# Attention steps reordered: transposition two steps back, values four back; in layer 1 two scores inside V's projection

**Profiler page.** The page is one execution under the profiler, slowest core; times in us unless marked ns, Lnnn a source line. Parts: engine busy times, 40 slices in busy tenths (PEclk is TensorE's granted clock), DMA queues, the critical chain, the costliest instruction groups (busy, mean ns, idle before and its releaser), DMA issues. The chain is left out here.

```text
span 2557.6 us, 32589 instructions
## 1 busy us (share of the span) xinstructions
PE 2344.2 (92%) x12520; PEld 1976.7 (77%) x12520; DVE 1431.1 (56%) x1973; ACT 1218.1 (48%) x1791; POOL 284.9 (11%) x225
## 2 busy tenths in 40 slices
PE   7987888889999999999998888888787999999997
PEld 2736777777699999989957778788676888888786
DVE  1245555554334443333344555545527999999897
ACT  2324445443243432323244444444336777777776
POOL 0002323331000000000002222222100000000000
PEclk9998888889999999999998988888888999999999
DMA  8052000003132432433241110012009999999997
GB/s 339 25 197 83 9 6 3 0 26 124 74 124 102 155 130 109 173 148 148 99 162 40 39 39 39 39 39 89 1 25 372 357 355 381 375 364 367 375 363 263
DMA packets 41431, 393.82 MB, mean 154 GB/s; under 512 B 5424, under 2 KB 5680, under 8 KB 11952
## 3 DMA queue, kind: packets, MB, share of 16 engines
q1 hardware_dynamic: 37696, 378.91, 38.2%
q0 software_dynamic: 3600, 13.11, 2.0%
HBM read 381.52 MB, written 11.53 MB: 154 GB/s over the span
## 5 line engine op out<-in xcount | busy, mean ns | idle before, releaser
L590 DVE TENSOR_TENSOR w_lo<-raw,w_hi 128x1024 fp32r<-128x1024 f32 (+1 forms) x181 | 211.0, 1171 | 364.1 <-ACT w_hi L585 364.1
L1964 DVE TENSOR_TENSOR w_lo<-raw,w_hi 128x1024 fp32r<-128x1024 f32 x302 | 362.2, 1222 | 27.7 <-ACT w_hi L1581 18.6
L585 ACT ACTIVATE w_hi<-raw 128x1024 fp32r<-128x1024 f32 (+2 forms) x202 | 200.5, 998 | 340.6 <-PE ps L402 325.0
L1581 ACT ACTIVATE w_hi<-raw 128x1024 fp32r<-128x1024 f32 x302 | 319.0, 1060 | 72.5 <-PE ps L402 54.3
L891 POOL TENSOR_TENSOR p<-p,rinv 128x768 f32<-128x768 f32 (+2 forms) x136 | 158.5, 1165 | 1256.9 <-DVE rinv L879 1256.9
L402 PE MATMUL ps<-xm_hi,w_hi 128*128 128x384 f32 x704 | 238.6, 339 | 0.3 <-issue 0.3
L402 PE MATMUL ps<-xm_hi,w_lo 128*128 128x384 f32 x704 | 235.4, 334 | 0.0
L402 PE MATMUL ps<-xm_lo,w_hi 128*128 128x384 f32 x704 | 235.3, 334 | 0.0
L402 PE MATMUL ps<-w_hi,xq_hi 128*128 128x512 f32 (+1 forms) x576 | 223.5, 388 | 1.4 <-DVE xq_lo L1956 1.4
L402 PE MATMUL ps<-w_hi,xq_lo 128*128 128x512 f32 (+1 forms) x576 | 215.8, 375 | 0.0
L402 PE MATMUL ps<-w_lo,xq_hi 128*128 128x512 f32 (+1 forms) x576 | 215.5, 374 | 0.0
(11 more groups left out here) (311 smaller groups left out, 5427.5 us busy)
## 6 DMA issues: line engine op xcount, KB each, us to landing
raw<-stream SPq DMA_DIRECT2D x168, 1536.0 KB, 8.5
raw_e<-stream SPq DMA_DIRECT2D x33, 1536.0 KB, 9.7
mod_e<-stream SPq DMA_DIRECT2D x15, 1536.0 KB, 10.2
mod_x<-stream SPq DMA_DIRECT2D x10, 1536.0 KB, 11.9
biasb<-bias SPq DMA_DIRECT2D x8, 896.0 KB, 4.5
res<-xT SPq DMA_DIRECT2D x1, 3072.0 KB, 10.6
raw<-fourier SPq DMA_DIRECT2D x2, 1536.0 KB, 13.4
raw<-stream SPq DMA_DIRECT2D x6, 512.0 KB, 3.6
```

Source lines behind the costliest of these rows:

```text
L585: act.activation(whi[r][:, 0:cols], src, ACT.Copy).then_inc(hi_ready[r], 1)
L590: dve.tensor_tensor(wlo[r][:, 0:cols], src, whi[r][:, 0:cols].bitcast(F32), ALU.subtract).then_inc(lo_ready[r], 1)
L1581: act.activation(ring_hi[r][:, :], raw_e[s][:, u % 3, :], ACT.Copy).then_inc(ring_hi_ready[r], 1)
L1964: dve.tensor_tensor(ring_lo[r][:, :], raw_e[s][:, u % 3, :], ring_hi[r][:, :].bitcast(F32), ALU.subtract).then_inc(ring_lo_ready[r], 1)
```

**Timings so far.**

| | before |
|---|---|
| median of 3 runs | 2558.95 us |
| profiled execution, its own time | 2559.43 us |
| its span | 2557.6 us |
| TensorE busy | 2344.2 us (92%) |
| VectorE busy | 1431.1 us (56%) |
| ScalarE busy | 1218.1 us (48%) |
| GpSimd busy | 284.9 us (11%) |

**Computes.**

```python
px = (xn @ w_in).reshape(B, S, 3, C_HEADS, C_DH)
qx = rms_norm(px[:, :, 0], g_q)
kx = rms_norm(px[:, :, 1], g_k)
vx = px[:, :, 2]
pc = (cn @ w_in[:, C_WIDTH:]).reshape(B, L, 2, C_HEADS, C_DH)
kc = rms_norm(pc[:, :, 0], g_k)
vc = pc[:, :, 1]
...
s_loc = einsum(q, k in the window) * scale + bias      # window of 8 x 16 tokens
s_ctx = einsum(q, kc) * scale
p = softmax(concatenate([s_loc, s_ctx]))
out = p_loc @ v in the window + p_ctx @ vc
```

**Patch.** On TensorE the loop has one more turn. The first four scores (in layer 1, where the first two are issued by `first`, the first three) stand ahead of the transpositions that they used to alternate with; from the fourth or fifth step on the scores of a step stand behind the values product four steps back and the transposition two steps back. The next pair's `head` stands between the last two values products, instead of ahead of both. ScalarE copies out the step four back instead of three back, and splits the transposed block two back ahead of the exp instead of one back behind it. In layer 1 scores 0 and 1 are issued ahead of the last two of the eight k blocks of V's projection, the query norms' small matmuls after the first two, V's turning stands behind scores 2, and V's copies and split stand inside steps 0 and 1 on ScalarE and VectorE.

```diff
@@ -740,7 +740,7 @@
     def operands(l):
         return (q0, k0, v0, p0, pt0, mix0) if l == 0 else (q1, k1, v1, p1, pt1, mix1)
 
-    def att_pe(pe, l, i, before, nxt, head):
+    def att_pe(pe, l, i, before, nxt, head, first=None, behind=None):
 
         A = a_sem[l]
         q, k, v, p, pt, mix = operands(l)
@@ -777,18 +777,27 @@
                           [t[:, n * P:(n + 1) * P] for t in pt[j % len(pt)]], n == 0, n == len(tiles) - 1)
             ins.then_inc(A["o"], 1)
 
-        for j in range(J + 3):
-            if j < J:
+        early = 4
+        if first:
+            first(scores)
+            early = 3
+        for j in range(J + 4):
+            if j < early and not (first and j < 2):
                 before(j)
                 scores(j)
-            if j == J + 1 and nxt:
+            if first and j == 2:
+                behind()
+            if j == J + 3 and nxt:
                 head(nxt[0])
-            if j >= 3:
-                values(j - 3)
-            if 1 <= j <= J:
-                turn(j - 1)
-
-    def att_act(act, l, i, nxt, head):
+            if j >= 4:
+                values(j - 4)
+            if 2 <= j <= J + 1:
+                turn(j - 2)
+            if early <= j < J:
+                before(j)
+                scores(j)
+
+    def att_act(act, l, i, nxt, head, values_hi=lambda j: None):
         A = a_sem[l]
         q, k, v, p, pt, mix = operands(l)
         steps = steps_of(l)
@@ -801,11 +810,16 @@
             act.activation(mix[h * 64:(h + 1) * 64, ds(i, 1), b * P:(b + 1) * P],
                            slot(j % 4, 768, 896)[h * 64:(h + 1) * 64, :], ACT.Copy).then_inc(A["oev"], 1)
 
-        for j in range(J + 3):
-            if j == J + 2 and nxt:
+        for j in range(J + 4):
+            if j == J + 3 and nxt:
                 head(nxt[0])
-            if j >= 3:
-                out(j - 3)
+            if j >= 4:
+                out(j - 4)
+            if 2 <= j <= J + 1:
+                n = len(steps[j - 2][2]) * P
+                act.wait_ge(A["t"], i * J + (j + 1))
+                act.wait_ge(A["o"], i * J + (j - 1))
+                act.activation(pt[j % npt][0][:, 0:n], slot((j - 2) % 4, 0, n), ACT.Copy).then_inc(A["hi"], 1)
             if j < J:
                 h, b, tiles, nl, _ = steps[j]
                 n = len(tiles) * P
@@ -820,19 +834,13 @@
                 else:
                     act.activation(p[j % 2][:, 0:n], p[j % 2][:, 0:n], ACT.Exp, bias=nneg[:, c:c + 1],
                                    accum_out=rsum[:, c:c + 1]).then_inc(A["exp"], 1)
-            if 1 <= j <= J:
-                n = len(steps[j - 1][2]) * P
-                act.wait_ge(A["t"], i * J + (j + 2))
-                act.wait_ge(A["o"], i * J + j)
-                act.activation(pt[(j - 1) % npt][0][:, 0:n], slot((j - 1) % 4, 0, n), ACT.Copy
-                               ).then_inc(A["hi"], 1)
-
+            values_hi(j)
             if l == 0 and 3 <= j <= 3 + 2 and nxt:
                 pair_hi(act, l, *nxt, ROLE_ORDER[j - 3])
             if l == 1 and j in (1, 3, 5) and nxt:
                 pair_hi(act, l, *nxt, ROLE_ORDER[j // 2])
 
-    def att_dve(dve, l, i, nxt):
+    def att_dve(dve, l, i, nxt, values_lo=lambda j: None):
         A = a_sem[l]
         q, k, v, p, pt, mix = operands(l)
         steps = steps_of(l)
@@ -877,6 +885,7 @@
             if j < J:
                 dve.wait_ge(A["exp"], i * J + (j + 1))
                 dve.reciprocal(rinv[:, c:c + 1], rsum[:, c:c + 1]).then_inc(A["inv"], 1)
+            values_lo(j)
             if l == 0 and 3 <= j <= 3 + 2 and nxt:
                 pair_lo(dve, l, *nxt, ROLE_ORDER[j - 3])
 
@@ -1203,28 +1212,34 @@
             ins.then_inc(A["ks"], 1)
             project(0, 2, SEQ, range(2, KC)).then_inc(used[0], 1)
             pe.wait_ge(lo_ready[2], i + (u[2] + LO0 + 1))
-            project(2, 3, T, range(KC)).then_inc(used[2], 1)
+            project(2, 3, T, range(2))
             pe.wait_ge(A["qsq"], i + 1)
             for b in range(4):
                 ins = pe.matmul(slot(2, 1000 + b * 2, 1002 + b * 2), sqq1[:, b * P:(b + 1) * P], half2[:, :],
                                 start=True, stop=True)
             ins.then_inc(A["rq"], 1)
+            project(2, 3, T, range(2, 6))
+
+            def first(scores):
+                pe.wait_ge(A["klo"], i + 1)
+                pe.wait_ge(A["qlo"], i + 1)
+                scores(0)
+                scores(1)
+                project(2, 3, T, range(6, KC)).then_inc(used[2], 1)
+
+            def behind():
+                pe.wait_ge(A["vc"], i + 1)
+                for tb in range(6):
+                    ins = pe.transpose(slot(3, tb * P, (tb + 1) * P), sq1[:, tb * P:(tb + 1) * P], ident[:, :])
+                ins.then_inc(A["vt"], 1)
 
             def before(j):
-                if j == 0:
-                    pe.wait_ge(A["klo"], i + 1)
-                    pe.wait_ge(A["qlo"], i + 1)
-                if j == 1:
-                    pe.wait_ge(A["vc"], i + 1)
-                    for tb in range(6):
-                        ins = pe.transpose(slot(3, tb * P, (tb + 1) * P), sq1[:, tb * P:(tb + 1) * P], ident[:, :])
-                    ins.then_inc(A["vt"], 1)
                 if j == 2:
                     pe.wait_ge(A["rqs"], i + 1)
                 if j == 3:
                     pe.wait_ge(A["vlo"], i + 1)
 
-            att_pe(pe, 1, i, before, nxt, head1)
+            att_pe(pe, 1, i, before, nxt, head1, first, behind)
 
         head1(0)
         pairs(pe, 1, pair1)
@@ -1511,13 +1526,18 @@
                 rows = slice(h * 64, h * 64 + 64)
                 ins = act.activation(q1[0][rows, h, :], qx1[rows, :], ACT.Copy)
             ins.then_inc(A["qhi"], 1)
-            act.wait_ge(used[2], i + (u[2] + USED0 + 1))
-            act.activation(sq1[:, :], slot(3, 0, T), ACT.Copy).then_inc(A["vc"], 1)
             act.wait_ge(A["rq"], i + 1)
             act.activation(rqs[:, 0:8], slot(2, 1000, 1008), ACT.Sqrt, bias=eps[:, 2:3]).then_inc(A["rqs"], 1)
-            act.wait_ge(A["vt"], i + 1)
-            act.activation(v1[0][:, :, :], slot(3, 0, T), ACT.Copy).then_inc(A["vhi"], 1)
-            att_act(act, 1, i, nxt, head1)
+
+            def values_hi(j):
+                if j == 0:
+                    act.wait_ge(used[2], i + (u[2] + USED0 + 1))
+                    act.activation(sq1[:, :], slot(3, 0, T), ACT.Copy).then_inc(A["vc"], 1)
+                if j == 1:
+                    act.wait_ge(A["vt"], i + 1)
+                    act.activation(v1[0][:, :, :], slot(3, 0, T), ACT.Copy).then_inc(A["vhi"], 1)
+
+            att_act(act, 1, i, nxt, head1, values_hi)
 
         head1(0)
         pairs(act, 1, pair1)
@@ -1847,11 +1867,15 @@
             ins.then_inc(A["qlo"], 1)
             dve.wait_ge(A["rqs"], i + 1)
             dve.reciprocal(rq[:, 0:8], rqs[:, 0:8]).then_inc(A["rqd"], 1)
-            dve.wait_ge(A["vhi"], i + 1)
-            dve.tensor_tensor(v1[1][:, :, :], slot(3, 0, T), v1[0][:, :, :].bitcast(F32), ALU.subtract
-                              ).then_inc(A["vlo"], 1)
             dve.wait_ge(A["rqd"], i + 1)
-            att_dve(dve, 1, i, nxt)
+
+            def values_lo(j):
+                if j == 1:
+                    dve.wait_ge(A["vhi"], i + 1)
+                    dve.tensor_tensor(v1[1][:, :, :], slot(3, 0, T), v1[0][:, :, :].bitcast(F32), ALU.subtract
+                                      ).then_inc(A["vlo"], 1)
+
+            att_dve(dve, 1, i, nxt, values_lo)
 
         pairs(dve, 1, pair1)
         phase_end(dve, "att1")
```

**Forecast.** At each pair's start TensorE was taken to be bound by the first softmax, not its own work. Layer 1's 28 us plus layer 0's 7 us made 35 us off 2559 us: 2524 us, between 2506 and 2543 us.

**After the run.** The kernel now needs 0.87% more time.

The changed kernel took 2581.87 us (median of 12 runs, 2568.74 to 2601.28), the kernel before 2561.55 us (12 runs, 2555.55 to 2566.90). The ratio is 1.0087, with a 95% interval of 1.0058 to 1.0116: slower by about 20 us, where 35 us less had been forecast. The spread has grown as well, from 11 us to 33 us. The profiled execution took 2571.12 us, its span is 2569.3 us, so the trace shows one of the faster executions.

What follows compares the result with a forecast made beforehand.

Steps and rivals of the forecast that it cites:

- At the start of a pair TensorE waits for the first softmax, held up by V's split; the change fills that hole: Start of layer 1 pairs: 4.85 us idle; VectorE takes scores 0 some 4.4 us earlier, idling of 2.2 and 1.5 us returns.
- Layer 1 gains 3.5 us a pair, 28 us: Layer 1's eight pairs: earlier first scores and V's work in the hole end each chain 3.5 us earlier, 28 us in all.
- Layer 0 gains 1.2 us a pair, 7 us: Layer 0's six pair starts: scores 2 and 3 move into a 2.24 us hole, about 1.2 us a pair, 7 us.
- From the fifth step on TensorE's order is the old one, so nothing is lost there: Layer 0's later steps: TensorE's order is unchanged from the fifth on; the moved head is worth nothing either way.
- The way to the other side: low parts that come late in all 136 steps, 2592 us: All 136 steps: VectorE and ScalarE deliver low parts late, half a us more each, about 2592 us; chance of slower 0.04.
- The clock stays full (4 to 5 us a pair) or falls to half behind the start's holes (2.5 us): Layer 1 pair starts: chain ends 4 to 5 us earlier at full clock, about 2.5 us if holes halve it; 3.5 taken.

**Why the prediction was wrong.**

**The cause.** The change moved ScalarE's copy of a finished product out of PSUM from ahead of the exp to behind it. TensorE's next scores write the slot which that copy empties. With the copy put back ahead of the exp, and all else of the change kept, the kernel took 2520.8 us; with it behind, 2581.9 us; the kernel before took 2561.6 us. The late copy alone, put into the kernel before, brought that from 2558.4 to 2598.8 us. In this order the slot that a step's scores need is emptied by a copy that stands behind the exp of the step just ahead of them, so a ring of four slots works as a loop of one step.

How it acts can be read in the changed kernel's timeline, in a pair of layer 1 with TensorE at full clock, two steps in a row:

```profile
1754.66 0.83 ACT L835 ACTIVATE p<-p,nneg 128x640 f32<-128x640 f32 x1 [2.85 <-DVE nneg L881]
...
1755.48 1.04 ACT L585 ACTIVATE w_hi<-raw 128x1024 fp32r<-128x1024 f32 x1
...
1756.43 0.25 ACT L810 ACTIVATE mix<-ps 64x128 f32<-64x128 f32 x1
...
1756.74 0.45 PE L402 MATMUL ps<-k_hi,q_hi 128*128 128x384 f32 x1 [2.12 <-ACT mix L810]
...
1757.93 0.62 DVE L873 SCALAR_TENSOR_TENSOR p<-ps,rq,biasb 128x384 f32<-128x384 f32 x1 [2.16 <-PE ps L402]
...
1760.02 0.83 ACT L835 ACTIVATE p<-p,nneg 128x640 f32<-128x640 f32 x1 [2.85 <-DVE nneg L881]
...
1760.85 0.25 ACT L810 ACTIVATE mix<-ps 64x128 f32<-64x128 f32 x1
...
1761.15 0.39 PE L402 MATMUL ps<-k_hi,q_hi 128*128 128x256 f32 x1 [1.40 <-ACT mix L810]
```

Scores at 1756.74, VectorE from 1757.93, exp at 1760.02, copy at 1760.85, next scores at 1761.15: a closed loop of 4.4 us for one step, and of about 5.4 us in the step ahead of it (scores at 1751.38 us, next scores at 1756.74), where a weight split of 1.04 us stands between exp and copy. With the copy ahead of the exp the same stretch of another pair runs in 3.1 us a step, with no wait on the copy:

```profile
1705.86 0.27 ACT L810 ACTIVATE mix<-ps 64x128 f32<-64x128 f32 x1 [1.93 <-PE ps L402]
1706.03 0.71 ACT L837 ACTIVATE p<-p,nneg 128x512 f32<-128x512 f32 x1
...
1708.99 0.27 ACT L810 ACTIVATE mix<-ps 64x128 f32<-64x128 f32 x1 [1.68 <-PE ps L402]
...
1709.46 0.83 ACT L837 ACTIVATE p<-p,nneg 128x640 f32<-128x640 f32 x1 [0.19 <-DVE nneg L883]
```

```profile
1706.18 0.44 PE L402 MATMUL ps<-k_hi,q_hi 128*128 128x384 f32 x1
...
1709.32 0.44 PE L402 MATMUL ps<-k_hi,q_hi 128*128 128x384 f32 x1
```

Here ScalarE sits idle until TensorE ends the product and copies at once; the exp behind it loses little, since VectorE is only just done (0.19 us of idle time ahead of the second one). That the copy cannot pass an exp that waits is also what the Trainium skill says ("TensorE: Matmul & The Clock Gate", section "Architectural detail: the array is 16× 32×32, not 1× 128×128": ScalarE's and VectorE's queues are strictly first in, first out); the timelines agree, with the copy directly behind exp or split each time.

**Where the loss lies.** A pair period runs from one pair's reciprocal of the keys' norms to the next pair's. Changed kernel against the same with the copy ahead, in the traces: layer 0's first five pair periods 315.0 against 307.2 us, layer 1's first seven 445.0 against 408.8 us. In layer 0 the clock is 0.91 in both, and the loss is idle time. In layer 1's 36.2 us, TensorE is idle 11.1 us longer and busy 25.1 us longer, at a clock of 0.85 against 0.92. That does not price the clock, for a slower TensorE fills with its own work the time in which it would have waited on the loop. Pairs with a like clock tell more. The fifth, sixth and seventh pair of layer 1 in the changed kernel, then the sixth and seventh with the copy ahead of the exp (stretch, length, busy time of PE, PEld, DVE, ACT and POOL, granted clock, DMA share, GB/s):

```profile
1594.10:1658.70 64.60, 61.05 (x332) 55.41 (x331) 31.58 (x57) 25.02 (x46) 16.58 (x14) 0.79 0.10 39
1658.70:1721.50 62.80, 55.21 (x332) 49.62 (x331) 31.51 (x56) 24.90 (x46) 16.60 (x14) 0.89 0.10 40
1721.50:1782.80 61.30, 52.22 (x332) 46.49 (x331) 31.48 (x56) 24.68 (x46) 16.60 (x14) 0.94 0.24 93
```

```profile
1618.30:1677.40 59.10, 55.29 (x332) 49.97 (x331) 31.55 (x56) 24.91 (x46) 16.58 (x14) 0.88 0.11 43
1677.40:1734.20 56.80, 52.06 (x332) 46.88 (x331) 31.32 (x56) 24.88 (x46) 16.58 (x14) 0.94 0.25 100
```

At like clock the late copy makes the sixth pair 3.7 us longer and the seventh 4.5 us; TensorE's waits for the copy in them are 4.3 and 4.8 us against 0.5 and 0.4 us. The first pair (clock 0.89 in both) is 1.8 us longer. With the mean of these, 3.3 us, as an estimate for each of the seven pairs, about 23 of the 36.2 us are the loop itself and about 13 us the lower clock. Inside the changed kernel, a clock of 0.79 instead of 0.94 made a pair only 3.3 us longer (64.6 against 61.3 us), as its waits for the copy shrank from 4.8 to 1.1 us.

**Point by point.**

- *At the start of a pair TensorE waits for the first softmax, held up by V's split; the change fills that hole.* Right. 4.85 us of idle time became 2.35 and 1.24 us, where 2.2 and 1.5 us had been forecast.
- *Layer 1 gains 3.5 us a pair, 28 us.* The kernel with the late copy lost in layer 1 instead (429.4 to 445.0 us in seven pairs). As the worth of the start alone the term is a bit high: with the copy ahead of the exp a pair period fell from 61.3 to 58.4 us, 2.9 us. All of it comes from taking two scores inside V's projection; with the new order of the steps alone, copy ahead, it was 61.3 us.
- *Layer 0 gains 1.2 us a pair, 7 us.* Too low. In the changed kernel five pairs are 13.2 us shorter, 2.6 us a pair, in spite of the late copy. With the copy ahead a period fell from 65.6 to 61.4 us, 4.2 us. In one pair that I compared, about 2.2 us of it lie between the first scores and the third transposition, about 0.9 us between the last transposition and the next pair's first scores, where the head now stands behind one of the two products, and the rest in the later steps.
- *From the fifth step on TensorE's order is the old one, so nothing is lost there.* This is the step that failed. It was said of layer 0, and layer 1's sum has no term for the later steps either. The first half is true, the conclusion is not: TensorE's list is the same, but ScalarE's is not, and TensorE's scores wait on it: the waits on the copy went from 6.4 to 40.8 us, and its late place costs 61 us of the changed kernel's time. The prediction compared the lists of one engine; the moved copy-out has no term in it.
- *The way to the other side: low parts that come late in all 136 steps, 2592 us.* The direction was this one and the size near (2582 us), but by luck, for the wait was another one. Waits for `pt_lo` went only from 8.2 to 10.1 us; those for the copy-out from 6.4 to 40.8 us. Slower had been given a chance of 0.04.
- *The clock stays full (4 to 5 us a pair) or falls to half behind the start's holes (2.5 us).* It did fall, and stayed down for longer than taken: about 24 us in the pair of layer 1 that I read, where the kernel before and the kernel with the copy ahead have about 14 us (the prediction read about ten). Its worth was sized for the start alone; the later steps were not in the sum. By the estimate above the clock is the smaller part of the loss, about 13 of 36.2 us.

With the copy kept ahead of the exp the sum of 2524 us would have been missed by only 3.2 us. That too would have been in part luck: by the periods above layer 0's six pairs gained about 25 us where 7 were forecast, layer 1's eight about 24 where 28 were, and the rest of the program took some of it back.

**What to carry to other kernels.**

When a software pipeline gets one stage deeper, write down for each engine what stands directly ahead of the instruction that frees a buffer, and not only the order on the busiest engine: a release that moves behind a wait for the newest step turns a ring of four slots into a loop of one step. Add that loop up from the rows (scores, VectorE, exp, copy: 4.4 us) and compare it with the engine's own work for a step (3.1 us). Where such a loop and a changing clock come together, the sum of the waits and the sum of the busy time both mislead, since a slower TensorE waits less; compare stretches at like granted clock (here 3.7 and 4.5 us a pair) before you give a share to either. The wider spread between runs went with the clock here: 33 us in twelve runs at 0.921 to 0.941. It is no sure sign of the loop: with the late copy alone in the kernel before, four runs lay within 11 us, at 0.940 to 0.942.

**What the runs showed of the hardware.**

The clock fell to half behind holes that are all short, and stayed there while TensorE was nearly always busy. In the third pair of layer 1 of the changed kernel no hole of TensorE was longer than 2.35 us. The clock fell at about 1486 us, in the hole of 1.24 us behind it, and was at half until about 1509.7 us. In 19 us of that time TensorE was busy for 18.38 us and waited twice for the copy, 0.39 and 0.24 us. So the waits on the copy inside that stretch do not by their length account for it; that the copy's place bears on the clock is shown by the kernels side by side (0.85 in layer 1 with the late copy, 0.92 with the copy ahead, and 0.90 with the late copy and two weight splits a pair taken out of the loop), and by which holes it does so is not shown. The Trainium skill ("TensorE: Matmul & The Clock Gate", section "A second HAM failure mode: psum-queue depth-cycling") tells, of a bf16 kernel, of short idle times between groups of matmuls, caused by cycling through PSUM, that make the clock swing between its two levels; these traces agree in that, in the pair just read, the clock goes from 1.00 to 0.50 and back with no hole over 2.35 us. What decides whether a given pair loses 14 or 24 us at half clock these runs do not show: in one execution of the changed kernel the mean clock of a pair of layer 1 went from 0.79 to 0.94, with the same matmuls in each pair, and the sixth pair had 0.89 and took 62.8 us in one execution and 0.74 and 70.9 us in another.

The Trainium skill ("Perfetto Trace Analysis", section "Optimization Strategy") reads a hole that repeats on the busy engine as a possible lack of room for the next tile. The repeated hole here was a wait for a slot of PSUM, but no fifth slot was needed: freeing it ahead of the exp instead of behind it took the waits from 40.8 to 5.3 us, with the same four slots.
